# Parking one weight chunk in PSUM during the second routing

**Profile.** One profiled execution on the slowest core, in us unless ns is written; L12 is line 12 of the kernel. 1 busy time (PEld: TensorE's weight loads), 2 busy tenths in 40 slices (PEclk: granted clock), 3 DMA queues, 4 the chain that ended last, 5 costly groups with the idle time before them and its releaser, 6 DMA issues.

```text
span 579.7 us, 9571 instructions
## 1 busy us (share of the span) xinstructions
PE 535.9 (92%) x4062; PEld 340.2 (59%) x4062; DVE 186.4 (32%) x316; ACT 177.0 (31%) x335; POOL 18.4 (3%) x38
## 2 busy tenths in 40 slices
PE   8999999999999959987899999999999999599866
PEld 6778787455545525452599878875555455254513
DVE  4897845311101101010485476453111011010102
ACT  5655835111011010110473787351111111011101
POOL 1017000000000000000000000000000000000000
PEclk9999999999999979997999999999999999799979
DMA  8999999999999999999999996798999999999995
GB/s 281 428 427 417 421 419 419 403 426 428 427 423 427 427 422 426 430 425 420 422 429 422 422 414 234 271 421 352 426 430 425 426 431 425 418 430 427 423 424 223
DMA packets 24531, 234.66 MB, mean 405 GB/s; under 512 B 2721, under 2 KB 3873, under 8 KB 6177
## 3 DMA queue, kind: packets, MB, share of 16 engines
q1 hardware_dynamic: 23824, 231.83, 95.9%
q0 software_dynamic: 656, 2.14, 0.9%
HBM read 232.91 MB, written 1.05 MB: 404 GB/s over the span
## 4 chain that ended last, share of the span: by engine, by line
PE 72%; DMA 15%; ACT 4%; DVE 4%; issue 4%; SPq 1%; ACTq 0%
PE psum L1471 18%; DMA raw<-stream 15%; PE psum L1499 10%; PE psum L1450 9%; PE psum L1527 9%; PE psum L333 5%; PE psum L334 5%; PE psum L335 5%; PE psum L501 1%; PE psum L504 1%; PE psum L503 1%; PE psum L1542 1%; ACT hid L1612 1%; PE psum L1508 1%; ACT whi L316 1%
## 5 line engine op out<-in xcount | busy, mean ns | idle before, releaser
L1471 PE MATMUL psum<-raw,x 128*32 128x512 f32 x736 | 97.0, 636 | 20.3 <-issue 12.2
L325 DVE TENSOR_TENSOR raw_lo<-raw,whi 128x1024 fp32r<-128x1024 f32 (+1 forms) x54 | 63.3, 1194 | 29.6 <-ACT whi L316 29.5
L1527 PE MATMUL psum<-y,pickT 128*128 128x256 f32 x256 | 68.9, 402 | 0.0
L1450 PEld LDWEIGHTS psum<-pick,h 128*128 128x128 f32 x512 | 58.7, 192 | 15.7 <-issue 13.4
L1422 DVE TENSOR_TENSOR pick<-pick,lists 128x256 f32<-128x256 f32 x16 | 6.8, 425 | 181.0 <-PE psum L1542 181.0
L1527 PEld LDWEIGHTS psum<-y,pickT 128*128 128x128 f32 x256 | 45.2, 191 | 31.3 <-issue 27.0
L1450 PE MATMUL psum<-pick,h 128*128 128x128 f32 x512 | 62.5, 279 | 1.0 <-DVE pick L1414 1.0
L316 ACT CAST whi<-raw 128x1024 fp32r<-128x1024 f32 (+1 forms) x54 | 53.5, 1015 | 31.1 <-PE psum L335 19.6
L1499 PE MATMUL psum<-raw,hid 128*32 128x256 f32 x864 | 54.9, 383 | 6.9 <-ACT hid L1612 6.5
L1471 PEld LDWEIGHTS psum<-raw,x 128*32 128x32 f32 x736 | 20.6, 113 | 61.5 <-issue 50.5
L1619 ACT COPY y<-psum 128x256 f32<-128x256 f32 x64 | 23.8, 373 | 81.0 <-PE psum L1499 81.0
(11 more groups left out here) (235 smaller groups left out, 593.5 us busy)
## 6 DMA issues: line engine op xcount, KB each, us to landing
raw<-stream SPq DMA_DIRECT2D x59, 2048.0 KB, 28.8
raw<-stream SPq DMA_DIRECT2D x51, 1024.0 KB, 14.6
late<-stream SPq DMA_DIRECT2D x13, 2048.0 KB, 18.6
late<-stream SPq DMA_DIRECT2D x18, 1024.0 KB, 12.3
raw<-stream SPq DMA_DIRECT2D x4, 512.0 KB, 20.7
late_alone<-stream SPq DMA_DIRECT2D x2, 1024.0 KB, 10.1
xT<-x_turned SPq DMA_DIRECT2D x4, 256.0 KB, 5.4
raw<-stream SPq DMA_DIRECT2D x4, 256.0 KB, 4.5
```

Of the source, the lines that this page charges most:

```text
L325: nc.vector.tensor_tensor(raw_lo[PLACE[c].place][:, cols], chunk(c)[:, cols], whi[:, n % SPLIT, cols].bitcast(F32), ALU.subtract).then_inc ...
L1450: mm = nc.tensor.matmul(psum[:, b, (k - ks[0]) * P:(k - ks[0] + 1) * P], h[:, t, k * P:(k + 1) * P], pick[:, t, :], start=(t == 0), stop=( ...
L1471: nc.tensor.matmul(psum[rows, b, :], lhs[:, rows], chunk(c)[:, e * W4:(e + 1) * W4], start=start, stop=stop).then_inc(moe_used, 1)
L1527: nc.tensor.matmul(psum[:, 4 + i, t * QUARTER:(t + 1) * QUARTER], pickT[:, t * P:(t + 1) * P], y[:, i % 2, :], start=(q == 0 and t == 0), ...
```

**Timings so far.**

| what | value |
|---|---|
| time of the runs | 582.7 us median (582.61 to 584.86) |
| the profiled execution | 581.5 us, span 579.7 us |
| mean granted TensorE clock | 0.976 |
| PE busy | 535.9 us (92%) |
| DVE, ACT busy | 186.4 us (32%), 177.0 us (31%) |
| moved by DMA | 234.66 MB, mean 405 GB/s |
| chain that ended last | PE 72%, DMA 15%, ACT 4%, DVE 4% |

**Computes.**

```python
def hierarchical_moe(x, w_rg, w_re, w_gate, w_up, w_down):
    g_logits = jnp.einsum('nd,dg->ng', xt, w_rg, preferred_element_type=jnp.float32)
    g_sel = jnp.argmax(g_logits, axis=-1)
    ...
    e_in_group = jnp.take_along_axis(e_logits, g_sel[:, None, None], axis=1)[:, 0]
    top_val, top_idx = lax.top_k(e_in_group, TOP_K)
    top_w = jax.nn.softmax(top_val, axis=-1) * g_weight
    ...
    for g in range(N_GROUPS):
        hid = jax.nn.silu(jnp.einsum('nd,edf->nef', xt, w_gate[g])) * \
            jnp.einsum('nd,edf->nef', xt, w_up[g])
        hid = hid * combine[:, g, :, None].astype(hid.dtype)
        out = out + jnp.einsum('nef,efd->nd', hid, w_down[g],
                               preferred_element_type=jnp.float32)
```

**Modification.** In the second layer ScalarE copies chunk 134 (the first of quad 1) into PSUM banks 4 to 7 once the transposes there are read, and copies it back into the place of chunk 125 once chunk 125 has been used. Chunk 134's own place counts as free in between and chunk 147 is the one that takes it; places() follows both. As banks 4 to 7 are taken, the gathers of the first quad use banks 3 and 2 in turn, in both layers; bank 2 holds the logits, so the group logits are first copied aside, and ScalarE's exponentials read the copy. The first scatters of that stage wait until chunk 134 is back. The hunks left out merge semaphores of the branch for overfull experts.

```diff
+PARKED, HOME_OF = MOE1 + PER_QUAD, MOE1 + 3
+PARK_FREE = OUT1 + 3.5
...
         for c, p in zip(chunks, chosen):
-            leaves = inside[p][-1] if inside[p] and free[p] == inside[p][-1] else None
+            leaves = PARKED if free[p] == PARK_FREE else inside[p][-1] if inside[p] and free[p] == inside[p][-1] else None
             found.append(Placed(p, chosen[0], told[chosen[0]], leaves))
             inside[p].append(c)
             free[p] = c
+            if c == PARKED:
+                home = found[HOME_OF].place
+                free[p], free[home] = PARK_FREE, c
+                inside[home].append(c)
...
+        def chunk(c):
+
+            return at_place(PLACE[HOME_OF if c == PARKED else c].place)
...
             place, leaves = PLACE[c].place, PLACE[c].leaves
-            if leaves is None:
+            if leaves == PARKED and place != PLACE[HOME_OF].place:
+                sp.wait_ge(parked, 4)
+            elif leaves is None:
...
+        glog = stat[:, 24:32].rearrange("p (t g) -> p t g", t=T)
...
+        def park_act(act):
+
+            act.wait_ge(m.hgT_dve, 8)
+            chunk_landed(act, PARKED)
+            for b in range(4):
+                nc.scalar.copy(bank(4 + b), at_place(PLACE[PARKED].place)[:, b * W4:(b + 1) * W4]).then_inc(parked, 1)
+
+        def unpark_act(act):
+            act.wait_ge(moe_used, EACH * (moe_no(HOME_OF) + 1))
+            for b in range(4):
+                nc.scalar.copy(chunk(PARKED)[:, b * W4:(b + 1) * W4], bank(4 + b)).then_inc(unparked, 1)
...
             rms_act(act, ph)
+            if layer == 1:
+                park_act(act)
             act.wait_ge(m.ngmax_ready, layer + 1)
-            for t in range(T):
-                nc.scalar.activation(gexp[:, 4 * t:4 * t + 4], logits[:, t, 0:4], ACT.Exp, bias=ngmax[:, t:t + 1],
+            act.wait_ge(m.glog_ready, layer + 1)
+            for t in range(T):
+                nc.scalar.activation(gexp[:, 4 * t:4 * t + 4], glog[:, t, :], ACT.Exp, bias=ngmax[:, t:t + 1],
...
             nc.vector.tensor_tensor(ediff, ediff, rstd, ALU.mult).then_inc(m.ediff_ready, 1)
+            nc.vector.tensor_copy(glog, logits[:, :, 0:GROUPS]).then_inc(m.glog_ready, 1)
...
-        GATHER_FIRST = ((3, range(0, 1)), (5, range(1, 2)), (6, range(2, 4)), (7, range(4, 6)), (4, range(6, 8)))
+        GATHER_FIRST = ((3, range(0, 1)), (2, range(1, 2)), (3, range(2, 4)), (2, range(4, 6)), (3, range(6, 8)))
...
             b, ks = gather_parts(q)[part]
+            if (q, part) == (0, 1):
+                pe.wait_ge(m.glog_ready, layer + 1)
...
-            chunk_landed(pe, c)
+            if c == PARKED:
+                pe.wait_ge(unparked, 4)
+            else:
+                chunk_landed(pe, c)
             four_pe(pe, 0, x[:, k, :], c, k == 0, k == KD - 1)
...
-            if q == 0:
-
-                pe.wait_ge(m.x_ready, gathers(layer, 1))
+            if (layer, q) == (1, 0):
+
+                pe.wait_ge(unparked, 4)
...
                 act.wait_ge(m.rowscale_ready, no(layer, q) + 1)
+                if (layer, q) == (1, 0):
+                    unpark_act(act)
```

More of the change, by code:

```diff
@@ L238, in two_places, with at_place @@
             return raw[place // 2] if place < RAW else late[(place - RAW - 1) // 2]
-        def chunk(c):
-            place = PLACE[c].place
+        parked, unparked = sem("parked"), sem("unparked")
+        def at_place(place):
             if place == RAW:
@@ L276, in load_chunks @@
             elif len(chunks) == 1:
-                sp.dma_start(chunk(c), from_stream(c)).then_inc(landed[PLACE[c].told_by], 16)
+                sp.dma_start(at_place(PLACE[c].place), from_stream(c)).then_inc(landed[PLACE[c].told_by], 16)
             else:
@@ L1258, in hybrid_kernel @@
         m = sems("moe", "rw_landed", "rows_scaled", "rowscale_ready", "hgT_act", "hgT_dve", "logits_done", "logitsT_ready", "routed",
-                 "ngmax_ready", "gsum_ready", "ediff_ready", "eexp_ready", "member_ready", "ranked", "spill_ready",
+                 "ngmax_ready", "glog_ready", "gsum_ready", "ediff_ready", "eexp_ready", "member_ready", "ranked", "spill_ready",
                  "pick_begun", "pick_ready", "pickw_ready", "gathered", "x_ready", "gate_ready", "hid_ready", "hid_turned",
                  "hidT_ready", "pickT_turned", "pickT_ready", "y_ready", "scattered", "h_added")
-        spill_sems = [sems(f"spill{i}", "h_turned", "hgT_ready", "landed", "gu_done", "gate_ready", "hid_ready",
-                           "hid_turned", "hidT_ready", "y_done") for i in range(2)]
+        spill_sems = [sems(f"spill{i}", "turned", "copied", "landed", "gu_done", "gate_ready", "hid_ready",
+                           "y_done") for i in range(2)]
         def moe_pool_loads(pool, layer):
@@ L1690, in spill_pe @@
                                                      h[:, t, k * P:(k + 1) * P], ident)
-                    mm.then_inc(spl.h_turned, 1)
-                pe.wait_ge(spl.hgT_ready, 4)
+                    mm.then_inc(spl.turned, 1)
+                pe.wait_ge(spl.copied, 4)
                 for n in range(ALL):
@@ L1706, in spill_pe @@
                                                      hid2[:, t, j * P:(j + 1) * P], ident)
-                    mm.then_inc(spl.hid_turned, 1)
-                    pe.wait_ge(spl.hidT_ready, n + 1)
+                    mm.then_inc(spl.turned, 1)
+                    pe.wait_ge(spl.copied, 4 + n + 1)
                     for i in range(DOWN_CHUNKS):
@@ L1723, in spill_act @@
                 for b in range(4):
-                    act.wait_ge(spl.h_turned, b + 1)
+                    act.wait_ge(spl.turned, b + 1)
                     for j in range(2):
@@ L1727, in spill_act @@
                                                    scale=gain_col(2 * layer + 1, 2 * b + j))
-                    ins.then_inc(spl.hgT_ready, 1)
+                    ins.then_inc(spl.copied, 1)
                 for n in range(ALL):
@@ L1735, in spill_act @@
                                              ).then_inc(spl.gate_ready, 1)
-                    act.wait_ge(spl.hid_turned, n + 1)
+                    act.wait_ge(spl.turned, 4 + n + 1)
                     if n:
@@ L1739, in spill_act @@
                     nc.scalar.copy(hidT2[:], bank(1).rearrange("p (t j s) -> p t j s", t=T, j=2)
-                                   ).then_inc(spl.hidT_ready, 1)
+                                   ).then_inc(spl.copied, 1)
             with act.Else():
@@ L1749, in spill_dve @@
                     if n:
-                        dve.wait_ge(spl.hid_turned, n)
+                        dve.wait_ge(spl.turned, 4 + n)
                     for t in range(T):
```

**After the run.** Run time stayed within half a per cent, up by 0.23%.

The changed kernel takes 584.49 us (median of 20 runs, 583.5 to 587.34); the kernel before, run beside it, 583.62 us (median of 20). The ratio is 1.0023, 95% interval 1.0013 to 1.0034: about 1.3 us slower (0.0023 x 583.6), with an interval of 0.8 to 2.0 us.

The account below looks back on a forecast made before the run. The weight stream was taken to bound the second expert stage: 2.1 us gained against 4.6 us of new holes, 2.5 us later, plus 0.2 us for the first gather, so 585.3 us, range 582.2 to 587.6.

Parts of the forecast that it names:

- the order of the places: Second expert stage: pair 158, 159 moves from places 14, 15 to 19, 20, which wait for chunk 139.
- What bounds the stage: Second expert stage: the weight stream bounds it, 417 to 429 GB/s from 395 to 430 us; the end hangs on it.
- The gain: Hole at 392 to 395 us: parking chunk 134 lets 147 be issued near 389; the stream gains 2.1 us.
- The loss: Load queue before 156 and 158: new holes of 1.1 and 3.5 us, 4.6 against 2.1 gained, 2.5 us later.
- the rival that the prediction set aside: Load queue after 400 us: never runs dry, whole gain kept, 580.6 us; faster given 0.14.
- the holes foreseen: Stream before chunks 156 and 158: holes of 1.1 and 3.5 us, 4.6 us together.
- The copy of the logits: Second layer's routing, ahead of the ranks: the extra copy delays the first gather by perhaps 0.2 us.
- The end: Last quad: stream's 2.5 us loss lasts for the rest; TensorE's longer waits could cost a little more.

**Why the prediction was right, and which term was mis-sized.**

The prediction was a loss of 2.6 us, from a stream that first gains 2.1 us and then loses more to the order of the places. The measured loss is 1.3 us (0.8 to 2.0). The direction and the order of the places held; the sum was too large, because it carried the whole loss of the stream to the end of the kernel. The measured median, 584.49 us, is within 0.8 us of the 585.3 us forecast partly by luck, since the kernel before, reckoned at 582.7 us, took 583.62 us beside it.

**What bounds the stage.** Said: the weight stream. Held up to the last quad: from 50 to 178 us after the start of the routing's transposes the stream moved 54.5 to 54.6 MB at 426 to 427 GB/s in all six traces, so there no kernel won back what its stream had lost by then. At 178 us the change had 6.57 MB left to move against 5.48 before, and 1.09 MB at 426 GB/s is 2.6 us.

**The gain.** Said: ScalarE has the time to park chunk 134, chunk 147 is issued near 389 us into its place, and a hole of 2.1 us in the stream is filled. Held: the four copies took 2.13 us, 147 was issued at 389.64, and the stretch 392 to 395 ran at 426 GB/s instead of 120.

**The loss, which is the main cause.** The change is slower because one pair of chunks, 158 and 159, now waits for chunk 139 to be used while all loads behind it wait too. Said: with chunk 147 in place 14, places 14 and 15 are no longer a free pair after chunk 135, so 158 and 159 go to places 19 and 20, which wait for chunk 139, and the queue runs dry for 1.1 us before 156 and 3.5 us before 158. Held: 158 was issued at 423.85 us, 8.4 us after 156, and the stream ran at 94 GB/s from 422 to 426, 3.1 us lost; the hole before 156 was 0.5 us. Two timed runs settle it. Holding that one pair back in the kernel before, so that 158 and all chunks behind it get the places that they have in the change, with nothing parked, gave a ratio of 1.0025 (1.0007 to 1.0044), as the change did. Keeping the parking and loading chunks 156 to 159 one by one, so that no pair is needed there, gave 0.9964 (0.9950 to 0.9978). Single loads alone, without the parking, gave 0.9996 (0.9981 to 1.0011). So without that wait parking is worth 1.3 to 2.9 us by the interval of its ratio, near the rival that the prediction set aside, a queue that does not run dry; with the wait all of it is gone and 1.3 us more.

The Trainium skill (DMA: Bandwidth & Descriptors, Anatomy of one DMA) says that DMA engines wait on no semaphores and that such a wait is made on the issuing sequencer before the transfer is handed over. The trace agrees: the engines' share fell to 0.41 from 422 to 426 us while the queue's next issue stood waiting until 423.85.

**A hole that was not foreseen.** Chunk 134 comes home into the place of chunk 125, so that place takes no new chunk, and 151 must wait for chunk 126: 334 GB/s from 402 to 406 us, 0.9 us lost. It was left out of the sum, but the holes foreseen were 0.5 and 3.1 us instead of 1.1 and 3.5, so that the total, 4.5 against 4.6, hardly moved. That fits the wait: the moment at which the pair is issued hangs on chunk 139 and not on the stream, 41.27 us after the start of the transposes in the change and in the kernel with only the pair held back alike. With all earlier loads landed by then, what was won or lost ahead of that moment counts for nothing behind it: the two streams moved 17.42 and 17.35 MB from 4 to 50 us after the transposes, with a megabyte parked and without. The hole at 402 us stays in the version with single loads.

**The copy of the logits.** Said: 0.2 us later at the first gather. Missed, in size: 0.0. The gather starts 8.97 us after the start of the transposes, 8.98 before; VectorE waited for the ranks anyway, 0.27 us before and 0.19 us now, and the copy of 0.16 us fits in that wait. With the parking left out, the rest of the change (the gathers' banks and this copy) measured 1.0003 (0.9985 to 1.0020).

**The end, which is the mis-sized term.** Said: the stream's loss counts in full, and TensorE's longer waits at the end could cost a little more. In the traces only part of the loss arrived. Three kernels lose no stream at 422 us: the kernel before, the same with chunks 156 to 159 loaded singly, and the change with the parking left out. The last gate and up pair started 2.9 to 3.2 us later in the change than in these (184.2 us after the transposes against 181.0, 181.3 and 181.4), but from there to the end it took 16.3 us, against 16.9, 17.7 and 19.3. The kernel with the pair held back also took 16.3. In the change the last sixteen down matmuls wait for their weights; in the kernel before, the second row, they do not:

```profile
576.77 1.07 PE L1535 MATMUL psum<-raw,hid 128*32 128x256 f32 x16 [0.34 <-DMA raw<-stream]
573.38 1.07 PE L1499 MATMUL psum<-raw,hid 128*32 128x256 f32 x16
```

They start 194.2 us after the transposes in the change, and 194.0 us with the pair held back, again after a wait for weights (0.21 us). In the three kernels that lose nothing they start after 191.6, 192.6 and 194.4 us, and none waits for weights there: what holds them up there is the quad's work ahead of them, and not the stream. So the 2.6 us of the stream came to 2.6, 1.6 and -0.2 us, 1.3 us in the mean.

What else differs is where the stretch at the low granted clock falls, 0.50 of full speed, 1.2 GHz. In the kernel before it covers 560 to 566 us, where the last sixteen gate and up matmuls took 3.53 us; in the run of the change without parking it reaches from 565 to 574, over the first down matmuls of the last quad, where thirty-two take 3.64 us instead of 2.02 with the change. With the change the clock is at 0.50 from 562 to 565, and the last pair starts at 566.79 at full clock and takes 1.92 us. It was also down from 538 to 541 us, after the new wait at 537, but there three later waits for weights (0.70, 0.96 and 2.39 us, up to 561.98) leave room for the delay. The mean granted clock of a whole execution is no different: 0.978 over 20 runs of the change and over 34 of the kernel before. Clock by stretch with the change:

```profile
562.00:563.00 1.00, 1.00 (x8) 0.18 (x8) 0.00 (x0) 0.00 (x0) 0.00 (x0) 0.50 0.96 410
...
565.00:566.00 1.00, 0.94 (x8) 0.00 (x0) 0.00 (x0) 0.00 (x0) 0.00 (x0) 0.83 1.00 418
566.00:567.00 1.00, 0.21 (x4) 0.16 (x8) 0.00 (x0) 0.00 (x0) 0.00 (x0) 1.00 1.01 418
```

and without the parking:

```profile
568.00:570.00 2.00, 1.50 (x10) 0.69 (x14) 0.00 (x0) 0.37 (x1) 0.00 (x0) 0.50 0.94 393
570.00:572.00 2.00, 2.00 (x24) 0.96 (x20) 0.00 (x0) 0.37 (x1) 0.00 (x0) 0.50 0.54 225
572.00:574.00 2.00, 2.00 (x11) 1.07 (x4) 0.00 (x0) 0.37 (x1) 0.00 (x0) 0.50 0.10 41
```

Ahead of each of these stretches TensorE stood waiting for weights (2.39 us ahead of 561.98 in the first, 2.38 us ahead of 563.76 in the second). The Trainium skill (TensorE: Matmul & The Clock Gate, HAM oscillation) says that a wait for data can make TensorE start the next work at the lower clock; the traces agree at these two places, where the granted clock is 0.50 from 562 and from 565 us, though not after every such wait: in the run without parking the eight matmuls behind a wait of 2.39 us at 558.95 took 1.06 us, at full clock. This is one trace of each kernel, and the three that lose nothing differ by 2.7 us at the start of the last down matmuls, so it is partly luck that their mean gives the 1.3 us measured. That the end gave back part of the stream's loss is read from the traces; how much of that is the clock is not shown, as no run set the clock apart. The version with single loads had its stream ahead of the kernel before by 5.48 - 4.99 = 0.49 MB, 1.2 us, and gained 1.7 us by the medians and 2.1 us by its ratio (1.3 to 2.9); its one trace is of the slowest of its eleven runs, 583.22 us, and that difference is not settled.

**What to carry to other kernels.**

A buffer freed early is worth only what the next waits leave of it. A load that waits for a fixed event, until the queue has run dry, wipes out what was gained ahead of it, as here: follow the placement on for a dozen transfers, above all where single loads turn into pairs that need two neighbouring places at once, and look for the first transfer that now waits for a later user. In a stage bounded by its stream the loss is the bytes not moved in the hole, and it stays for as long as the stream is the bound. At the end of a kernel look which is later, the last bytes or the engine's own work: here a stream 2.6 us later made the kernel 1.3 us slower, and in traces of one part of the program the end took 16.3 to 19.3 us, so the sum over the stream alone was not good to better than a microsecond or two.

**What was not expected of the hardware.**

ScalarE copies 128x512 float32 from SBUF into PSUM in 0.58 us (2.13 us for four, which overlap) and back in 0.60 us (2.05 us for four), so that a megabyte is out and in again for 4.2 us of an engine that was idle. From the start of the last gate and up matmuls the same remaining work took 16.3 to 19.3 us in six traces, with the granted clock at 0.50 in different parts of it.
